# The sums of weighted cache values in a hybrid decoder step: all by VectorE block transposes, with another plan of the units and ScalarE weighting each first tile

### What does this kernel compute?

```python
def diff_attn_sample(q, k_new, v_new, k_pool, v_pool, page_table, lam, slopes):
    k_past = k_pool[page_table].reshape(DB, past, H_DIFF, 2, DK_DIFF)
    v_past = v_pool[page_table].reshape(DB, past, H_DIFF, DV_DIFF)
    ...
    p = jax.nn.softmax(jnp.concatenate([s_past, s_new], axis=-1), axis=-1)
    a = p[:, :, 0] - lam * p[:, :, 1]
    return (jnp.einsum('bhqk,bkhd->bqhd', a[..., :past], v_past)
            + jnp.einsum('bhqk,bkhd->bqhd', a[..., past:], v_new))
...
def dilated_sample(q, k_new, v_new, k_buf, v_buf, slopes):
    for window, r in DILATIONS:
        ...
        p = jnp.exp(s - lse[..., None])
        outs.append(jnp.einsum('bhqj,bqjhd->bqhd', p, vg))
    return combine_by_denominator(outs, lses)
...
def memory_attn(q, mk, mv):
    s = jnp.einsum('bshd,bmhd->bhsm', q, mk) * HEAD_DIM ** -0.5
    p = jax.nn.softmax(s, axis=-1)
    return jnp.einsum('bhsm,bmhd->bshd', p, mv)
```

### What does the change do?

The late groups' sums are made as those of groups 0 and 1: a block transpose and a reduction on VectorE for each sample and one gather of four matmuls on TensorE for each group. TensorE's `turn_values` and ScalarE's sums are gone. The first page of every value set is weighted on ScalarE (`first_tile`), not on VectorE; the second page waits for it, and its unit counts for both in the semaphore that frees pages. The plan has new costs for the units and for the sums, puts at most two units in a slot (first tiles not counted), starts its pace afresh after every forced wait, and places the late keys later: the memory's after group 1's third pair of samples (index 2) and not its second, the window's amid the value units of its fourth pair and not after its third.

```diff
@@ -54,7 +54,10 @@
 FIRST_SPLITS = (0, 2, 4, 6, 7)
 SOFT_AT = (0, 3, 5, 7, 8)
-LATE_KEYS = (1, 2)
+LATE_KEYS = 2
+UNIT_COST = {'dk': 1.25, 'dv': 0.95}
+LATE_UNIT_COST = {'dk': 1.6, 'dv': 1.2}
+SUM_COST = 2.4
 PAGE_RING = 6
@@ -377,18 +380,20 @@
             tail += value_units(g, p) + [("do", (g, p))]
 
-    at = order.index(("do", (1, LATE_KEYS[0]))) + 1
+    at = order.index(("do", (1, LATE_KEYS))) + 1
     order[at:at] = order_late[0]
-    at = order.index(("do", (1, LATE_KEYS[1]))) + 1
+    at = order.index(("dv", (1, 7, 3)))
     order[at:at] = order_late[1]
     order += tail
-    cost = lambda kind, what: 1.4 if kind == "dk" and what[0] >= WINDOW else 1.0
-    fold_cost = 2.2
-    n_units = sum(cost(*o) for o in order if o[0] in ("dk", "dv")) + fold_cost * DB
+    first_tile = lambda kind, what: kind == "dv" and what[2] == 0
+    cost = lambda kind, what: 0.3 if first_tile(kind, what) else (UNIT_COST if what[0] < WINDOW else LATE_UNIT_COST)[kind]
+    fold_cost = SUM_COST
+    n_units = sum(cost(*o) for o in order if o[0] in ("dk", "dv")) + fold_cost * len(PAIRS)
     first, end = DONE[AT["qd", 1, 1]] + 4, DONE[AT["gw", 3, 0]] - 2
     room = [max(0.3, 1.5 * span[s] - load[s]) for s in range(n_slots)]
     total = sum(room[first:end])
     s, passed, done = first, 0.0, 0
+    passed0, done0, units_in = 0.0, 0, [0] * n_slots
     summed, soft_end, keys_end = {}, {}, {}
@@ -400,17 +405,14 @@
             for j in range(2):
                 summed[g, 2 * p + j] = s + j + (2 if g < WINDOW else 1)
-                if g < WINDOW:
-                    put(summed[g, 2 * p + j], "vsum", (g, 2 * p + j), 1.4)
-                else:
-                    put(summed[g, 2 * p + j], "do", (g, 2 * p + j), 0.0, 0.45)
-            if g < WINDOW:
-                done += fold_cost
-                if p == DB // 2 - 1:
-                    put(summed[g, DB - 1] + 2, "gather", g, 0.0, 0.45)
+                put(summed[g, 2 * p + j], "do", (g, 2 * p + j), 1.4)
+            if p == DB // 2 - 1:
+                put(summed[g, DB - 1] + 2, "gather", g, 0.0, 0.45)
+            done += fold_cost
         else:
             g, b, t = what
-            while s < end - 1 and passed + room[s] < done * total / n_units:
+            pace = (total - passed0) / (n_units - done0)
+            while s < end - 1 and (passed + room[s] - passed0 < (done - done0) * pace or units_in[s] >= 2):
                 passed += room[s]
@@ -419,14 +421,16 @@
                     before_g, before_p = PAIRS[i - 2]
                     least = max(least, summed[before_g, 2 * before_p + b % 2])
-            while s < least:
-                passed += room[s]
-                s += 1
+            if s < least:
+                passed += sum(room[s:least])
+                s, passed0, done0 = least, passed, done
             assert s < end, (kind, what, s)
             slots[s].append((kind, what))
-            keys_end[g] = s
+            units_in[s] += not first_tile(kind, what)
+            if kind == "dk":
+                keys_end[g] = s
             done += cost(kind, what)
-    fin0 = max(summed[WINDOW, DB - 1], DONE[AT["vw", 3, 0]] + 2)
+    fin0 = max(summed[WINDOW, DB - 1] + 2, DONE[AT["vw", 3, 0]] + 2)
     for k in range(3):
...
@@ -458,7 +462,7 @@
             if kind == "fin":
                 banks = "ob" if what == 1 else ""
-            if kind in ("do", "gather"):
+            if kind == "gather":
                 banks = free[-1]
@@ -546,8 +550,9 @@
 Q_STORE = {0: 0, 1: 1, MEMORY: 2, WINDOW: 3}
 UNITS = [(s, kind == "dv", what) for s, jobs in enumerate(PLAN) for kind, what, _ in jobs if kind in ("dk", "dv")]
+FIRST_TILE_AT = {(g, b): i for i, (g, b, t) in enumerate(unit for _, value, unit in UNITS if value and unit[2] == 0)}
 UNIT_AT = {(value, unit): i for i, (_, value, unit) in enumerate(UNITS)}
-SUM_AT = {what: i for i, what in enumerate(what for jobs in PLAN for kind, what, _ in jobs if kind == "vsum")}
+DO_AT = {what: i for i, what in enumerate(what for jobs in PLAN for kind, what, _ in jobs if kind == "do")}
 LANDED = []
...
@@ -1292,8 +1298,8 @@
 
                 pe.wait_ge(s_fold, 1)
-                pe.wait_ge(s_vsum, SUM_AT[g, DB - 1] + 1)
-                bank, full, free, n = turned_bank(g)
+                pe.wait_ge(s_vsum, DO_AT[g, DB - 1] + 1)
+                bank, full, free, n = gather_bank(g)
                 if n:
@@ -1301,17 +1307,6 @@
                     last = nc.tensor.matmul(bank[:, 0:32].rearrange("p (k b) -> p k b", b=DB), fold[:, at_q:at_q + P], cols,
                                             start=(q == 0), stop=(q == P // SIDE - 1))
-                last.then_inc(full, 1)
-
-            def turn_values(g, b):
-
-                i = PAIRS.index((g, b // 2))
-                pe.wait_ge(s_unit, UNIT_AT[True, (g, b, G_TILES[g] - 1)] + 1)
-                bank, full, free, n = turned_bank((g, b))
-                if n:
-                    pe.wait_ge(free, n)
-                for k in range(4):
-                    last = nc.tensor.transpose(bank[:, k * P:(k + 1) * P], v_acc[:, 2 * (i % 2) + b % 2, k * P:(k + 1) * P], ident[:, :])
                 last.then_inc(full, 1)
...
@@ -1539,22 +1532,34 @@
                         act.dma_start(value_blocks[kind][q, :, :, j, :], src).then_inc(s_vout, 16)
 
-            def sum_values(g, b):
-
-                bank, full, free, n = turned_bank((g, b))
+            def first_tile(g, b):
+
+                i, unit = PAIRS.index((g, b // 2)), UNIT_AT[True, (g, b, 0)]
+                slot = unit % PAGE_RING
+                acc = v_acc[:, 2 * (i % 2) + b % 2, :]
+                act.wait_ge(s_decay, GROUPS.index(g) + 1)
+                if i >= 2:
+
+                    before_g, before_p = PAIRS[i - 2]
+                    act.wait_ge(s_vturn, DO_AT[before_g, 2 * before_p + b % 2] + 1)
+                act.wait_ge(s_page[slot], LANDED[unit])
+                n = 2 if g < WINDOW else 4
+                for k in range(n):
+                    seg = slice(k * 512 // n, (k + 1) * 512 // n)
+                    if g < WINDOW:
+                        col = 16 * g + b * 2 + k
+                        a = dec_a[:, 0, col:col + 1]
+                    else:
+                        a = scores_of(g)[:, 0, b * H + k:b * H + k + 1]
+                    last = nc.scalar.activation(acc[:, seg], pages[:, slot, seg], ACT.Copy, scale=a)
+                last.then_inc(s_first, 1)
+
+            def gather_out(g):
+
+                bank, full, free, n = gather_bank(g)
                 act.wait_ge(full, n + 1)
-                for k in range(4):
-
-                    dst = cat_t[:, 3 * H + k, SEQ + b:SEQ + b + 1] if g == MEMORY else o_s[:, 4 * g + k, b:b + 1]
-                    turned = bank[:, k * P:(k + 1) * P]
-                    last = nc.scalar.activation(turned, turned, ACT.Identity, accum_out=dst)
-                last.then_inc(free, 1)
-
-            def gather_out(g):
-
-                bank, full, free, n = turned_bank(g)
-                act.wait_ge(full, n + 1)
-                nc.scalar.activation(o_s[:, 4 * g:4 * g + 4, :], bank[:, 0:32].rearrange("p (k b) -> p k b", b=DB), ACT.Copy).then_inc(free, 1)
+                dst = cat_t[:, 3 * H:4 * H, SAMPLE] if g == MEMORY else o_s[:, 4 * g:4 * g + 4, :]
+                nc.scalar.activation(dst, bank[:, 0:32].rearrange("p (k b) -> p k b", b=DB), ACT.Copy).then_inc(free, 1)
 
@@ -1638,10 +1643,10 @@
                     elif kind == "A":
                         step_exp(what)
-                    elif kind == "do":
-                        sum_values(*what)
                     elif kind == "gather":
                         gather_out(what)
+                    elif kind == "dv" and what[2] == 0:
+                        first_tile(*what[:2])
                     elif kind == "P":
...
@@ -1979,19 +1984,16 @@
                 i = PAIRS.index((g, b // 2))
                 slot = done[0] % PAGE_RING
+                done[0] += 1
+                if t == 0:
+
+                    return
                 acc = v_acc[:, 2 * (i % 2) + b % 2, :]
-                if t == 0 and i >= 2:
-
-                    before_g, before_p = PAIRS[i - 2]
-                    before = before_g, 2 * before_p + b % 2
-                    if before_g < WINDOW:
-                        dve.wait_ge(s_vturn, SUM_AT[before] + 1)
-                    else:
-                        _, full, _, n = turned_bank(before)
-                        dve.wait_ge(full, n + 1)
-                dve.wait_ge(s_page[slot], LANDED[done[0]])
-                if t:
-
+                dve.wait_ge(s_page[slot], LANDED[done[0] - 1])
+                if t == 1:
+
+                    dve.wait_ge(s_first, FIRST_TILE_AT[g, b | 1] + 1)
+                else:
                     dve.wait_ge(s_unit, UNIT_AT[True, (g, b, t - 1)] + 1)
@@ -2001,16 +2003,12 @@
                     else:
                         a = scores_of(g)[:, t, b * H + k:b * H + k + 1]
-                    if t == 0:
```

(33 more changed lines are left out.)

### Where does the old version spend its time?

One profiled execution on the slowest core, in us unless ns is written; L12 is line 12 of the kernel. 1 busy time (PEld: TensorE's weight loads), 2 busy tenths in 40 slices (PEclk: granted clock), 3 DMA queues, 4 the chain that ended last, 5 costly groups with the idle time before them and its releaser, 6 DMA issues.

```text
span 1010.9 us, 23748 instructions
## 1 busy us (share of the span) xinstructions
PE 985.6 (97%) x7959; PEld 965.4 (96%) x7959; DVE 757.0 (75%) x2745; ACT 411.9 (41%) x1019; POOL 57.8 (6%) x122
## 2 busy tenths in 40 slices
PE   7999999999999999999999999999999999999995
PEld 7999999999989999999999999998999999999995
DVE  6682277878988888889878677588774786688874
ACT  6772222222323323333323443223665365555552
POOL 0100000000000000000100000000001000000002
PEclk9999999999999999999999999999999999999998
DMA  9963289999989987787776696898782524334424
GB/s 275 305 182 111 67 263 278 292 295 283 277 234 268 270 240 222 226 223 229 218 208 182 191 280 164 239 307 236 216 226 65 150 74 147 104 98 144 126 84 169
DMA packets 298870, 206.44 MB, mean 204 GB/s; under 512 B 62976, under 2 KB 252022, under 8 KB 298102
## 3 DMA queue, kind: packets, MB, share of 16 engines
q1 hardware_dynamic: 247598, 197.52, 65.2%
q10 hardware_dynamic: 51152, 7.42, 4.4%
HBM read 193.12 MB, written 11.76 MB: 203 GB/s over the span
## 4 chain that ended last, share of the span: by engine, by line
PE 82%; DVE 6%; DMA 4%; issue 3%; ACT 2%; SPq 2%; ACTq 1%; POOL 0%; DVEq 0%; POOLq 0%
PE z L1155 62%; PE z L1181 9%; DMA pages<-in_cache_k_win_dram 2%; PE s_ps L1214 2%; PE o_ps L1251 1%; DVE w_lo L1772 1%; DVE v_acc L2007 1%; ACT w_hi L1425 1%; DVE pages L1974 1%; PE o_ps L1256 1%; PE s_ps L1087 1%; PE t_ps L1241 1%; PE t_ps L1201 1%; PE s_ps L1219 1%; DMA pages<-in_cache_mem_k_dram 1%
## 5 line engine op out<-in xcount | busy, mean ns | idle before, releaser
L1155 PE MATMUL z<-act_hi,w_hi 128*128 128x260 f32 (+1 forms) x2048 | 441.5, 292 | 2.4 <-DVE w_lo L1772 2.4
L1155 PE MATMUL z<-act_hi,w_lo 128*128 128x260 f32 (+1 forms) x2048 | 422.5, 283 | 0.0
L1155 PE MATMUL z<-act_lo,w_hi 128*128 128x260 f32 (+1 forms) x2048 | 421.7, 282 | 0.0
L1155 PEld LDWEIGHTS z<-act_hi,w_hi 128*128 128x128 f32 x2048 | 322.4, 189 | 9.8 <-issue 4.5
L1155 PEld LDWEIGHTS z<-act_lo,w_hi 128*128 128x128 f32 x2048 | 319.8, 188 | 0.0
L1155 PEld LDWEIGHTS z<-act_hi,w_lo 128*128 128x128 f32 x2048 | 319.7, 188 | 0.0
L1425 ACT ACTIVATE w_hi<-w_raw 128x512 fp32r<-128x512 f32 x302 | 186.8, 627 | 254.3 <-PE z L1155 175.5
L1772 DVE TENSOR_TENSOR w_lo<-w_raw,w_hi 128x512 fp32r<-128x512 f32 x302 | 206.5, 687 | 100.0 <-ACT w_hi L1425 99.5
L1974 DVE CUSTOM_DVE_ANT_0 pages<-pages,q_bc 128x128 f32<-128x128 f32 x640 | 144.6, 286 | 44.7 <-DMA pages<-in_cache_k_diff_dram 21.7
L2007 DVE SCALAR_TENSOR_TENSOR v_acc<-pages,dec_a,v_acc 128x256 f32<-128x256 f32 x224 | 93.9, 477 | 2.1 <-DMA pages<-in_cache_v_diff_dram 1.9
L1565 ACT ACTIVATE probs<-probs,st_n 128x128 f32<-128x128 f32 (+3 forms) x48 | 26.8, 558 | 90.7 <-DVE st_n L1913 90.3
(11 more groups left out here) (242 smaller groups left out, 1082.6 us busy)
## 6 DMA issues: line engine op xcount, KB each, us to landing
w_raw<-in_w_in_dram SPq DMA_DIRECT2D x224, 256.0 KB, 4.8
pages<-in_cache_k_diff_dram SPq DMA_DIRECT2D x128, 256.0 KB, 5.5
pages<-in_cache_v_diff_dram SPq DMA_DIRECT2D x128, 256.0 KB, 3.6
w_raw<-in_w_out_dram SPq DMA_DIRECT2D x64, 256.0 KB, 2.8
w_raw<-in_w_mem_kv_dram SPq DMA_DIRECT2D x32, 256.0 KB, 7.0
cat<-in_x_prompt_dram SPq DMA_DIRECT2D x8, 1024.0 KB, 6.7
q_bc<-q_rows_dram SPq DMA_DIRECT2D x32, 256.0 KB, 6.9
pages<-in_cache_mem_k_dram SPq DMA_DIRECT2D x16, 256.0 KB, 6.7
```

The source lines that it names most:

```text
L1155: last = nc.tensor.matmul(zb[:, bank, 0:b - a], lhs[:, w], rhs[:, kt, a:b], start=(kt == 0 and m == 0), stop=(kt == KT - 1 and m == 2))
```

### How fast was the old version?

| | before |
|---|---|
| median of three runs | 1014.66 us (1011.89 to 1015.55) |
| profiled execution, its own time | 1013.01 us |
| its span in the trace | 1010.9 us |
| mean granted TensorE clock | 0.997 of full speed |
| TensorE (PE) busy | 985.6 us, 97% |
| VectorE (DVE) busy | 757.0 us, 75% |
| ScalarE (ACT) busy | 411.9 us, 41% |
| GpSimd (POOL) busy | 57.8 us, 6% |

### Faster or slower?

The edit cost 0.96% of the run time.

The kernel after takes 1024.21 us, the median of four runs (1023.58 to 1025.91), against 1014.96 us for the kernel before on the same chip: a ratio of 1.0096 with a 95% interval of 1.0078 to 1.0114. It is slower by about 9.7 us (0.0096 x 1015), and outside the range that was given. The profiled execution took 1024.77 us, with a span of 1023.0 us against 1010.9.

The account below looks back on a forecast made before the run. TensorE was taken to bound the kernel: 1014.7 - 5.1 (transposes less gathers) - 0.5 (their wait for VectorE) - 1 (cap) + 2 (new waits) = 1010.1 us, taken as 1009 us. The range was 1003 to 1016 us.

Parts of the forecast that it names:

- TensorE bounds the kernel, so what leaves its queue is saved: Late sums on TensorE: 16 sums' transposes removed save 5.8 us, two new gathers cost 0.7 us, net 5.1 us.
- First tiles on ScalarE, busy 31 us of 50 in the late stretch, cost almost nothing: From 700 to 750 us: 2 us charged for new waits, from late splits and ScalarE held at a page before converting weights.
- VectorE gives away 13.3 us of late first tiles and so gains: Last stretch: VectorE takes 22.2 us of sums, gives ScalarE 13.3 us of first tiles, ending with some 9 us more work.
- The cap of two units and the new pace: Plan's slots: the cap should break up pile-ups that make weight splits late, a wait of 2.4 us; credited 1 us.
- The strongest way to a slower time: Last slots: late keys fill VectorE, its split queue runs dry, about 1021 us; slower by over 0.5% had chance 0.14.

### Why was the prediction wrong?

The main cause of the measured 9.7 us is the work that was moved to ScalarE. With every first tile back on VectorE and all else as in the kernel after, the ratio to the kernel before was 1.001 and not 1.0096, so those tiles cost 8.7 us; with the old plan the same move cost 10 us (1.0059 to 1.016). In the places looked at ScalarE worked its queue in order. The first tiles, 1.70 us for a pair in the early groups (differential attention) and 2.43 us in the late ones, stand there ahead of the conversion of the next weight, and VectorE needs both: the accumulator for its second tile and the converted weight for its split. With the tiles cut to one column and every wait kept, the kernel took 1008.52 us (0.9946 of before); with the tiles whole but VectorE not waiting for them, 1018.92 us (1.0046): of the 23.0 us that VectorE had waited for the tiles, 14.3 came back as longer waits for conversions (127.1 to 141.4 us).

What reaches TensorE is the delay of VectorE's softmax steps, splits and PSUM reads behind that. Between the profiled executions with the first tiles on VectorE and on ScalarE, TensorE's idle time grew from 28.9 to 36.4 us and its busy time from 982.3 to 986.6 us. The idle time grew at waits for the scaled attention output from VectorE (0.8 to 4.2 us), the softmax results from ScalarE (2.7 to 4.3 us) and the weight splits (1.5 to 2.7 us). The busy time grew because matmuls ran at the lower level of TensorE's clock behind some of the waits: pairs started 0.43 us apart in place of 0.24, for about 3.5 us behind a wait of 2.71 us and as long behind one of 1.97 us. I reckon that as 3.5 x (1 - 0.24 / 0.43) = 1.5 us at each such place. The longest wait of the kernel after, 4.73 us with 5.2 us at the lower level behind it, is not of this cause in the main: 3.89 us of it were there with the first tiles on VectorE, and 0.6 us in the kernel before.

Step by step:

- *TensorE bounds the kernel, so what leaves its queue is saved: 5.1 us net for 64 transposes against two gathers.* The mechanism was right, but the sum was too large, and it is a saving only while VectorE and ScalarE keep up. A gather was taken to cost 0.35 us, as four transposes do; the trace of before shows eight matmul records for one, and 0.81 us until the projection resumes:

```profile
495.52 0.98 PE L1302 MATMUL t_ps<-sums,fold 128*128 128x32 f32 x8
496.33 0.48 PE L1155 MATMUL z<-act_hi,w_hi 128*128 128x260 f32 x2
```

  So the net was about 5.8 - 1.6 = 4.2 us. With the first tiles on VectorE TensorE's busy time did fall, by 3.3 us (985.6 to 982.3), but its idle time rose by 3.6 us (25.3 to 28.9), most of it that wait of 3.89 us: the saving was eaten at once by waiting. With the first tiles cut short the window stage (from the first to the last value matmul of the prompt's window attention) took 115.1 us against 119.3 before; in the kernel after it took 123.8 us. The sums alone, in the slots of the old plan, made the kernel slower, 1.0059: VectorE was then busy 74.72 us of the 80 us from 690 us, and TensorE waited 9.6 us in six waits for softmax steps.
- *First tiles on ScalarE, busy 31 us of 50 in the late stretch, cost almost nothing: 2 us are charged for all new waits, ScalarE held at a page among them.* This is the step that failed. ScalarE hardly waited for pages: 2.6 us in the whole kernel. Its busy share was no measure of the room, since the tiles stood at a place where VectorE waits for them and for what comes behind them. The term was 8.7 us for the first tiles alone. It was also looked for in one stretch only: with the 16 late tiles alone back on VectorE the ratio was 1.0062, so the early groups' tiles, which the prediction counted only as relief for VectorE, cost 5.3 us of it and the late ones 3.5 us (which of the two is larger is within the noise).
- *VectorE gives away 13.3 us of late first tiles and so gains.* With the old plan and the new sums, moving the tiles took VectorE from 74.72 to 61.27 us of the 80 us from 690 us, and TensorE's busy time there did not rise (69.78, then 69.26 us). Relief that was bought with a wait in the middle of the chain was worth nothing there.
- *The cap of two units and the new pace are credited 1 us.* Too little: with the sums on VectorE and the first tiles there too, the new plan brought 1.0059 down to 1.001, about 5 us. TensorE's wait for splits, from which I had read its worth, is a small part of that: 1.9 us with the old plan and 1.5 us with the new. Which of the plan's parts (the cap, the pace, the costs, the later keys) did it was not tried.
- *The strongest way to a slower time: late keys crowd the last slots, VectorE fills up, 1021 us.* The time is close to the measured 1024 us, and the cause is another: that closeness is luck. In the kernel after VectorE is hardly busier than before in the 80 us from 690 us (59.58 against 58.40 us). The crowding did show where VectorE kept its first tiles: 72.30 us of 80 with the new plan and 74.72 with the old.

Taken in this order, the parts of the change are +6 us (sums on VectorE), -5 us (the new plan), +8.7 us (first tiles on ScalarE). The new plan with the old sums was not run, so its worth by itself is not known.

The Trainium skill, page "Perfetto Trace Analysis", section "Optimizing Scalar/DVE Operations", says that if VectorE is saturated, moving some work to ScalarE may make sense. Here it did not: in the 80 us where VectorE was busy 74.72 us the move brought TensorE nothing (69.78 us busy, then 69.26), and the kernel as a whole became slower by 1.0%, most of it in an earlier stage. The same section gives ScalarE a larger cost per instruction on SBUF data than VectorE (some 93 against 60 ns). The trace agrees in direction: eight tiles of 128 columns took ScalarE 2.43 us, and VectorE 1.65 us.

### What carries over to other kernels?

Before work is moved to an engine with a low busy share, look at the place in its queue: which instructions come behind the moved ones, who waits for them, and whether the work ran beside something there before. In a shared chain (here ScalarE converts, VectorE splits, TensorE multiplies) the engines behind such a place wait for the length of the moved work, and the average of busy time shows nothing of that. Before a wait in the trace is blamed on the move, look for it in the run without the move: here the longest one, 4.73 us, was still 3.89 us there. To tell a wait from the work that is waited for, cut the work to one column and keep the waits: this one run showed that the place and the semaphores alone cost little, and what the length costs (15 us, from 1.0096 to 0.9946). Set beside it the work on its old engine (here 6.5 us, from 1.001 to 0.9946): only the difference is the move's.

### What did the runs show of the hardware?

- Taking away a wait of 23.0 us in total (VectorE for ScalarE's first tiles) gave back 5 us; 14.3 us of it came back as waits for the weight conversions (127.1 to 141.4 us). At the place that was looked at, a wait of 3.26 us became one of 2.98 us at the next instruction that needs ScalarE.
- An idle TensorE can be paid twice. In the kernel after, idle times of 1.97, 2.71 and 4.73 us were followed by the lower clock level, with pairs of matmuls 0.43 us apart in place of 0.24. Behind the shortest (it ended at 666.47 us) the pairs ran at full speed for 1.3 us first and slowed only then; the mean granted clock was 0.52 from 667.6 to 671.1 us.
- It is not always so. In the same kernel a wait of 1.98 us that ended at 743.12 us was followed by full clock. With the late first tiles back on VectorE a wait of 2.84 us, at the same instruction as the 2.71 us above, was too (1.00 from 487.0 to 492.0 us), and so was one of 2.80 us with the new sums alone in the old plan (1.00 from 732.6 to 742.0 us). What decides between them was not tried.
